# Input projection of a hybrid mixer: the fourth tile's banks, the order of the token work, and the spacing of the decay chain are changed

### Which function is being tuned?

```python
y = xf * rsqrt(mean(xf * xf) + EPS) * w              # pre-norm, then the modulation -> u
p = u @ w_in                                         # 2048 -> z, xBC, dt, qkv, beta, alpha
xbc = silu(dwconv5(xBC) + bias)                      # B, C and x of the state-space mixer
dt = softplus(dt_raw + bias);  beta = sigmoid(beta_raw)
loga = dt * -exp(a_log);  acum = cumsum(loga)        # the decays, in chunks of 128 tokens
y_diag = (C B^T * exp(acum_t - acum_s)) @ (x * dt)   # per head and chunk
h = h * exp(acum_end) + B^T @ (x * dt * exp(acum_end - acum))
y_off = (C @ h) * exp(acum)
```

### What was edited?

Tile 3 takes the bank pair of tile 0 in place of tile 1's, and tile 4 takes tile 1's; the wait before a tile's first unit follows that. In the lead-in, k = 0 is begun ahead of the first weight unit and k = 2 to 8 (before: 2 to 5) stand ahead of the split of the fifth unit; the loads of x move forward to match, and the constants are loaded at i = 9 in place of 4. The decay chain, before at i = 14 to 24, now runs over i = 14 to 28. Two reciprocals over 64x768 are gone: 1/(1+e) of the softplus correction is an exponential of the negated logarithm on ScalarE, and that of the sigmoid is taken after the transpose, on 128x96. The first group's scan starts 6 units later, the second group's 2 units later.

```diff
-    SCAN0, HEAD0 = [33, 105], [36, 108]
+    SCAN0, HEAD0 = [39, 107], [42, 110]
-    cb_at = {21: 0, last[tile_no["C", 1]] + 8: 1}
+    cb_at = {26: 0, last[tile_no["C", 1]] + 8: 1}
         def banks(t):
-            return (s1, s2) if t == LEAD - 1 else (lat[t % 2], ctx[t % 2])
+            if t == LEAD - 1:
+                return s1, s2
+            n = (t + 1) % 2 if t < LEAD else t % 2
+            return lat[n], ctx[n]
+        def user_before(t):
+            return t - LEAD if t < LEAD + 2 else t - 2
         def lead_in(split, make):
-            for i in range(LEAD * W_U):
-                if i < LEAD:
-                    split(i)
-                    if i < 2:
-                        make(i)
-                    continue
+            make(0)
+            for i in range(LEAD):
+                split(i)
+            make(1)
+            for i in range(LEAD, LEAD * W_U):
                 split(i)
                 for k in u_at.get(i, ()):
                     make(k)
-        u_at = {3: range(2, 6), 4: range(6, 8), 5: range(8, 10), 6: range(10, 12), 7: range(12, 14), 8: range(14, 16), 9: range(16, 18)}
+        u_at = {3: range(2, 9), 4: range(9, 11), 5: range(11, 13), 6: range(13, 15), 7: range(15, 17), 8: range(17, 18)}
...
-                x_at = {3: (3,), 4: (4, 5, 6, 7), 6: (8, 9), 7: (10, 11), 9: (12, 13), 10: (14, 15)}
+                x_at = {2: (1, 2, 3), 3: (4, 5, 6, 7), 4: (8, 9), 5: (10,), 6: (11, 12), 7: (13, 14), 8: (15,)}
-                    if i < 3:
-                        load_x(i)
+                    if i == 0:
+                        load_x(0)
-                    if i == 4:
+                    if i == 9:
                         sp.dma_start(neg[:], dr.consts[:, C_NEG:C_NEG + 2 * P].rearrange("p (d q) -> p d q", d=2)).then_inc(c_loaded, 16)
...
-                    before = t - 2 if t - 2 != LEAD - 1 else t - 4
                     if hu == 0 and t >= LEAD:
+                        before = user_before(t)
...
ScalarE, i = 17
-                        act.activation(lnu, u, ACT.Ln).then_inc(dec_a, 1)
+                        act.activation(lnu, u, ACT.Ln)
+                        act.drain()
+                        act.activation(sg, lnu, ACT.Exp, scale=-1.0).then_inc(dec_a, 1)
VectorE, i = 16, 17, 19 (before 18), 22 (before 19)
-                        dve.reciprocal(sg, ex)
-                        dve.reciprocal(ex, u)
...
-                        dve.tensor_copy(qc(Q_DT)[:, :, BETA0:ALPHA0], cr(three[2][:, 0:W])[:, :, BETA0:ALPHA0])
+                        dve.reciprocal(qc(Q_DT)[:, :, BETA0:ALPHA0], cr(three[2][:, 0:W])[:, :, BETA0:ALPHA0])
TensorE's steps of the chain: i = 16, 18, 20 -> 17, 20, 23
```

More of the change, by code:

```diff
@@ L759, in _ @@
                             sp.dma_start(bias[ALPHA0:NSMALL, n:n + 1], gd.rearrange("a d h -> (d h) a")).then_inc(b_loaded, 16)
-                    if i < LEAD * W_U and i >= 3:
+                    if i < LEAD * W_U:
                         for k in x_at.get(i, ()):
                             load_x(k)
-                    if i == 29:
+                    if i == 34:
                         sp.wait_ge(dec_d, 6)
@@ L911, in decay @@
                 def decay(i):
-                    if i == 16:
+                    if i == 17:
                         pe.wait_ge(dec_d, 3)
                         pe.wait_ge(taps_done, conv_no[LEAD - 1] + 1)
-                        for n, src in enumerate((ab, xs, sg)):
+                        for n, src in enumerate((ab, xs, ex)):
                             for c in range(NCH):
@@ L918, in decay @@
                         mm.then_inc(dec_p, 1)
-                    if i == 18:
+                    if i == 20:
                         pe.wait_ge(dec_d, 4)
@@ L924, in decay @@
                         mm.then_inc(dec_p, 1)
-                    if i == 20:
+                    if i == 23:
                         pe.wait_ge(dec_d, 5)
@@ L1012, in decay @@
                         act.wait_ge(dec_d, 2)
-                        act.activation(lnu, u, ACT.Ln).then_inc(dec_a, 1)
-                    if i == 22:
+                        act.activation(lnu, u, ACT.Ln)
+                        act.drain()
+                        act.activation(sg, lnu, ACT.Exp, scale=-1.0).then_inc(dec_a, 1)
+                    if i == 26:
                         act.wait_ge(dec_d, 5)
@@ L1098, in decay @@
                         dve.tensor_tensor(ln, ab, ln, ALU.subtract)
-                        dve.reciprocal(ex, u)
+                        dve.tensor_scalar(xs, xs, 0.0, None, ALU.max)
+                    if i == 19:
+                        dve.wait_ge(dec_a, 2)
                         dve.drain()
-                        dve.tensor_tensor(ln, ln, ex, ALU.mult)
-                        dve.tensor_scalar(xs, xs, 0.0, None, ALU.max)
+                        dve.tensor_tensor(ln, ln, sg, ALU.mult)
+                        dve.tensor_tensor(xs, xs, lnu, ALU.add)
                         dve.drain()
                         dve.tensor_tensor(xs, xs, ln, ALU.add)
[L1105 to L1108, removed]
                         dve.tensor_scalar(rate[:], rate[:], -1.0, None, ALU.mult)
@@ L1112, in decay @@
                         dve.drain().then_inc(dec_d, 1)
-                    if i == 19:
+                    if i == 22:
                         dve.wait_ge(dec_p, 1)
@@ L1116, in decay @@
                         dve.tensor_copy(qc(Q_DT)[:, :, 0:BETA0], cr(three[1][:, 0:W])[:, :, 0:BETA0])
-                        dve.tensor_copy(qc(Q_DT)[:, :, BETA0:ALPHA0], cr(three[2][:, 0:W])[:, :, BETA0:ALPHA0])
+                        dve.reciprocal(qc(Q_DT)[:, :, BETA0:ALPHA0], cr(three[2][:, 0:W])[:, :, BETA0:ALPHA0])
                         dve.drain().then_inc(dec_d, 1)
-                    if i == 21:
+                    if i == 25:
                         dve.wait_ge(dec_p, 2)
@@ L1129, in decay @@
                         dve.drain().then_inc(dec_d, 1)
-                    if i == 24:
+                    if i == 28:
                         dve.wait_ge(dec_p, 3)
```

### What did one profiled run look like?

The page is one execution under the profiler, slowest core; times in us unless marked ns, Lnnn a source line. Parts: engine busy times, 40 slices in busy tenths (PEclk is TensorE's granted clock), DMA queues, the critical chain, the costliest instruction groups (busy, mean ns, idle before and its releaser), DMA issues. The chain is left out here.

```text
span 3819.7 us, 46977 instructions
## 1 busy us (share of the span) xinstructions
PE 3575.4 (94%) x18468; PEld 2955.2 (77%) x18468; DVE 1838.3 (48%) x2882; ACT 1488.2 (39%) x2123; POOL 372.8 (10%) x316
## 2 busy tenths in 40 slices
PE   7978999999987987997969999999998999999998
PEld 5867888888867886996737777788776777778887
DVE  7666564475516676763164444433324444343332
ACT  6654343244323123112236555422324655542221
POOL 1430130030002212120010000000000000000000
PEclk8988999999998998998989999999999999999999
DMA  9872233233440011004332222233342222223242
GB/s 368 281 243 70 77 97 86 78 97 108 120 147 31 1 48 54 1 1 155 121 109 87 79 81 83 87 105 99 121 135 79 83 77 87 77 94 99 94 135 86
DMA packets 146119, 389.77 MB, mean 102 GB/s; under 512 B 14416, under 2 KB 34128, under 8 KB 145392
## 3 DMA queue, kind: packets, MB, share of 16 engines
q1 hardware_dynamic: 138416, 359.93, 28.9%
q0 software_dynamic: 7488, 26.88, 2.1%
HBM read 357.20 MB, written 29.56 MB: 101 GB/s over the span
## 5 line engine op out<-in xcount | busy, mean ns | idle before, releaser
L2101 PE MATMUL lay_acc<-lay_u_hi,lay_whi 128*128 128x512 f32 x2240 | 898.1, 401 | 0.0
L2101 PE MATMUL lay_acc<-lay_u_hi,lay_wlo 128*128 128x512 f32 x2240 | 874.3, 390 | 0.0
L2101 PE MATMUL lay_acc<-lay_u_lo,lay_whi 128*128 128x512 f32 x2240 | 873.0, 390 | 0.0
L2397 DVE TENSOR_TENSOR lay_wlo<-lay_stage,lay_whi 128x1024 fp32r<-128x1024 f32 x288 | 360.8, 1255 | 525.7 <-ACT lay_whi L2238 525.3
L2101 PEld LDWEIGHTS lay_acc<-lay_u_hi,lay_whi 128*128 128x128 f32 x2240 | 421.5, 188 | 106.8 <-issue 21.9
L2101 PEld LDWEIGHTS lay_acc<-lay_u_lo,lay_whi 128*128 128x128 f32 x2240 | 421.6, 188 | 91.3 <-issue 6.7
L2101 PEld LDWEIGHTS lay_acc<-lay_u_hi,lay_wlo 128*128 128x128 f32 x2240 | 420.9, 188 | 89.8
L2238 ACT ACTIVATE lay_whi<-lay_stage 128x1024 fp32r<-128x1024 f32 x288 | 302.9, 1054 | 473.3 <-PE lay_acc L2101 417.3
L854 PE MATMUL proj_lat<-proj_u_hi,proj_whi 128*128 128x512 f32 x832 | 341.7, 411 | 31.7 <-DVE proj_u_lo L1066 25.6
L1057 DVE TENSOR_TENSOR proj_wlo<-proj_stage,proj_whi 128x512 fp32r<-128x512 f32 x212 | 152.4, 720 | 372.7 <-ACT proj_whi L964 371.9
L854 PE MATMUL proj_lat<-proj_u_lo,proj_whi 128*128 128x512 f32 x832 | 328.6, 395 | 0.0
(11 more groups left out here) (418 smaller groups left out, 5760.9 us busy)
## 6 DMA issues: line engine op xcount, KB each, us to landing
lay_stage<-units_dram SPq DMA_DIRECT2D x288, 512.0 KB, 3.3
proj_stage<-in_units_dram SPq DMA_DIRECT2D x212, 256.0 KB, 2.7
front_stage<-in_w_ada_dram SPq DMA_DIRECT2D x96, 512.0 KB, 5.0
front_stage<-in_w_kv_dram SPq DMA_DIRECT2D x32, 512.0 KB, 5.0
out_stage<-in_w_out_dram SPq DMA_DIRECT2D x16, 1024.0 KB, 5.0
proj_area<-scr_arow SPq DMA_DIRECT2D x32, 256.0 KB, 4.1
tokens_x_sb<-in_xT_dram SPq DMA_DIRECT2D x4, 1536.0 KB, 9.5
proj_area<-in_xT_dram SPq DMA_DIRECT2D x16, 384.0 KB, 3.9
```

The source lines that it names most:

```text
L2101: mm = pe.matmul(bank_of(t)[:], w[:, i % SLOTS, k, :], u[:, kt, :], start=(kt == n == 0), stop=(kt == KT - 1 and n == 2))
L2397: dve.tensor_tensor(wlo[:, i % SLOTS, :, :], stage[:, i % DEEP, :, :], whi[:, i % SLOTS, :, :].bitcast(F32), ALU.subtract)\
```

### How fast was the old version?

| | before |
|---|---|
| time, median of 3 (lowest to highest) | 3822.91 us (3817.07 to 3824.59) |
| profiled execution, time and span | 3821.48 us, span 3819.7 us |
| TensorE matmul busy | 3575.4 us (94%) |
| VectorE / ScalarE busy | 1838.3 us (48%) / 1488.2 us (39%) |
| matmuls of the projection at L854 begin / last begins | 278.5 / 1122.9 us |
| L1063, L1066: one k of u on VectorE | 950 ns + 956 ns |
| L972, L977: one k of u on ScalarE | 1.3 us + 0.83 us |
| L1080: eight taps of one convolved tile on VectorE | 4.7 us |
| L1175: one of eight weight products of a head on VectorE | 343 ns |
| L1057: the rest of one unit on VectorE | 0.69 us |

### Faster or slower?

Run time stayed within half a per cent, down by 0.41%.

The changed kernel takes 3805.16 us (median of 6 runs, 3803.79 to 3806.91) against 3820.61 us for the kernel before (median of 6, 3817.07 to 3824.59). The ratio is 0.9959, with a 95% interval of 0.9947 to 0.9972: 15.4 us or 0.4% faster. The profiled execution took 3804.99 us.

The account below looks back on a forecast made before the run. TensorE was taken to bound the kernel, also where the change acts. Gains of 8 + 5.6 + 2.4 + 3 = 19 us, less 1 us charged, gave 3805 us, with a range of 3797 to 3814 us.

Parts of the forecast that it names:

- five short holes: TensorE between 278 and 480 us: busy but for these, and each hole moves the end one for one.
- The bank swap: Unit 12 waits for tile 0, evacuated before TensorE comes; hole of 6.2 and slow clock of 1.9 us go: 8 us.
- The reciprocals: Ahead of the copy of B: without them most of 4.8 + 2.1 us goes, 1.3 us stay: 5.6 us.
- The product of C and B: TensorE's wait there goes, as the decays' last step comes a unit later than they need: 2.4 us.
- The lead-in: Before the fifth split, three more k fill VectorE's idle time; TensorE starves briefly, only earlier: 3 of 6.9 us.
- The taps and the heads' weights: Same iteration, about 10 us of VectorE at once; TensorE runs four units behind the splits: 1 us charged.
- the slower side: Taps and weights make the scan's steps late, some 2 us per each of 16 heads: about 3836 us; chance of slower 0.03.

### Why was the prediction right?

The predicted time was 3805 us and 3805.16 us was measured. The direction and the main causes were right. That the total was met so closely is luck: two terms were mis-sized in opposite directions, and the forecast took 18 us off a starting point of 3822.9 us, the median of three runs, where six runs gave 3820.6 us and the gain was 15.4 us.

**What made the kernel faster.** Between 277 and 405 us TensorE stood still behind VectorE and, behind three of these stops, ran at half clock for a while. The change removed nearly all of this. In the projection, from the first to the last of its products, TensorE's waits fell from 17.9 to 5.7 us (12.2 us), and its busy time for the same work from 825.5 to 820.0 us (5.5 us). Together that is the 17.7 us by which this stage was measured shorter. The busy time fell because the clock was low less often: before there were three stretches behind stops, with granted means of 0.66, 0.81 and 0.79 over 10 us, worth an estimated 2.4, 1.9 and 2.1 us (busy time in the window times what the mean lacks to 1), after there was one, with 0.83, worth 1.7 us. Some of the rest lies at the start, where the mean over 275 to 285 us was 0.55 before and 0.68 after. The prediction had 2.8 us for the first, in which TensorE also waited 2.9 of the 10 us, and it counted five short holes where there were seven, three of them for u and one of 0.4 us; its sum has the waits for u as one term and misses only the 0.4 us.

**The bank swap, predicted 8 us.** The step said that unit 12 would no longer wait for the taps of tile 1. With the swap alone the 6.2 us hole was gone and TensorE came to the turned B 8.4 us earlier, 0.5 us of it from the start. The step was right; as part of the whole change no wait stands in its place, while alone 1.1 us of it reappeared at the turned B, a stretch of low clock came behind a later stop, and the stage was 5.5 us shorter.

**The reciprocals, predicted 5.6 us.** The step said that the reciprocal of 4.95 us stood ahead of the copy of B and that 1.3 us of the wait would stay. The wait left is 1.1 us (and 0.2 us for the other turn), and with both large reciprocals put back into the changed kernel it is 5.9 us and the stage 6.7 us longer. What took their place is a reciprocal over 128x96 and an exponential on ScalarE:

```profile
344.21 0.55 DVE L1102 TENSOR_SCALAR proj_area<-proj_area 64x768 f32<-64x768 f32 x1
...
345.29 0.68 DVE L1155 COPY proj_b_tok<-proj_tb 128x512 f32<-128x512 f32 x1
...
367.34 0.75 DVE L1122 RECIPROCAL mixers_tq<-proj_nb 128x96 f32<-128x96 f32 x1
```

A reciprocal here costs by its elements per partition: 4.95 us for 768, 0.75 us for 96, where a multiplication by a scalar over 768 takes 0.55 us. The Trainium skill says on the page "VectorE: DVE Perf Modes", in the section "First, the fixed hardware budget", that a reciprocal is an iterated divide with a repeat count of 8; the trace agrees with a factor of about that size (4.95 against 0.55 us is 9).

**The product of C and B, predicted 2.4 us.** The wait is gone, and it stays gone with the reciprocals put back, so the later place of that product and the spacing of the steps removed it, which of the two was not separated. The step was right.

**The lead-in, predicted 3 us of 6.9.** This term failed in size. The step said that rounds of 6.1 us against 4.24 us of a unit would starve TensorE again, only earlier. It did starve, but for 0.8 and 0.5 us only, and with stops that short the clock stayed at 1.00, so ScalarE's rounding of unit 12 came 7.2 us earlier: 1.5 us from the start, which the prediction held unchanged, and 5.7 us behind it. With the new lead-in alone it was 6.9 us, counted from the end of the stage in front. The likely reason, argued and not tested by itself: VectorE had three more k of u ready early, and TensorE used up that stock over the slow rounds.

**The taps and the heads' weights, charged 1 us.** This term failed too. The step said that TensorE's four units of lead would hide 10 us of VectorE work in one iteration (the taps, weights and sums took 8 us). The lead hides the splits, but not a head's diagonal, for which VectorE must first have added up the head before, the last work of that very iteration: at 888 us TensorE waited 1.8 us, and the clock was 0.83 over the 10 us around it. With only the second group's scan and heads put back by two units, the stage was 3.5 us shorter than in the changed kernel. In the first group the wait was 1.3 us, and moving that group as well took 1.0 us more off TensorE's idle time. The mechanism named for the slower side was thus real, at 4.8 us and not 32: only the diagonal at 611 us and the one at 888 us waited, for 3.1 us in all, and the low clock behind the second cost 1.7 us. Both lie where the tiles have no context part and a unit takes TensorE 2.7 us in place of 4.2. All sixteen heads had their weights right behind a tile's taps, where none had before. Thirteen of the others met this pile of work beside wide units and did not wait, nor did the last one, whose tile has four taps (3.2 us) and not eight. That the width of the units decides is the likely reading; it was not varied by itself.

**The sum.** The predicted terms were 8, 5.6, 2.4 and 3 us, less 1 us: 18 us. As measured they are about 8, 5.6, 2.4 and 7.2 us, with 0.4 us of one more wait, less 4.8 us: some 19 us, and the end of the projection came 19.3 us earlier. The lead-in brought 4.2 us more than its term and the taps took 3.8 us more than theirs. The end of the kernel came 16.5 us earlier in the profiled executions (15.4 us by the medians). The difference from 19.3 us is no effect of the change that any run here shows: the part behind the projection varies between kernels whose instructions there are identical, as the last section tells.

### What carries over to other kernels?

Read a hole on the bounding engine together with the clock of the 10 us behind it: here the stops cost over a third more than their length (17.9 us of waits and some 6.4 us of low clock), and filling a hole down to about a microsecond won both. When work is moved along a shared index, look at what it meets there, and separate what the bounding engine has prefetched from what it needs at once: a lead of four units in the weights hid nothing of a wait for a fresh result. And where the whole time wanders by as much as the gain, compare the length of the stage that the change touches, and within it TensorE's idle and busy time: a lead that is read at one unit counts work that is only done later as won.

### What did the runs show of the hardware?

**The same instructions took different times behind the projection.** From the last product of the projection to the end, the profiled executions took 2697.0 us (before), 2699.8 us (changed) and 2690.2 us (lead-in alone: 3810.0 - 1119.8); over the eight kernels they took 2690.2 to 2700.3 us. The second mixer, before and with the lead-in alone, as windows over the whole of it:

```profile
1137.00:1728.00 591.00, 506.93 (x3984) 478.52 (x3984) 398.15 (x807) 155.57 (x237) 115.21 (x90) 0.93 0.07 29
```

```profile
1133.00:1719.00 586.00, 501.10 (x3984) 472.04 (x3984) 398.70 (x808) 156.19 (x237) 115.23 (x90) 0.94 0.08 30
```

The 3984 products are the same and TensorE's idle time is nearly so (84.1 and 84.9 us); its busy time differs by 5.8 us, with a mean clock of 0.93 against 0.94. In the profiled executions the kernel with the lead-in alone is 9.7 us shorter than the kernel before: 3.5 us in the stage and 6.8 us behind it, less 0.6 us by which its first product began later. So most of its lead arose where its instructions are those of the kernel before; for the 11.6 us of the medians this is likely, but no trace shows them. A spread of this size shows within one kernel: 19 runs of the kernel before lay between 3815.59 and 3825.86 us. Likewise a hole of 2.3 to 2.4 us at the product of C and B was followed by 0.83 over 10 us in two kernels and by 1.00 in the kernel before. The Trainium skill, page "TensorE: Matmul & The Clock Gate", section "What's actually happening", states that the clock has two levels only and that the count of matmuls at the low one is run-variable. The traces agree: in windows of 1 us the kernel before shows 0.50 from 342 to 348 us and 1.00 from 349 us, with 0.62 only where it changes, and about the same stop was followed by either level. Whether the lead-in's place in time makes the fast case likelier was not isolated.

**A logarithm followed by an exponential loaded two tables.** ScalarE's timeline in the changed kernel:

```profile
344.06 1.28 ACT L1019 ACT_TABLE_LOAD   x1
345.36 0.84 ACT L1019 ACTIVATE proj_area<-proj_area 64x768 f32<-64x768 f32 x1
346.26 1.28 ACT L1021 ACT_TABLE_LOAD   x1
347.55 0.85 ACT L1021 ACTIVATE proj_area<-proj_area 64x768 f32<-64x768 f32 x1
```

The Trainium skill, page "ScalarE: Activation LUTs", section "Table sets: the hidden batching unit", states that a logarithm and then an exponential need one load, as one set has both. Here each got its own load of 1.28 us; the measurement decides. No wait of TensorE in the projection ended on it, so it cost nothing that the trace shows.
